# Collecting the tokens of an expert group already turned, with the first group's collection split in two

### What does this kernel compute?

```python
def _merge_and_ffn(x, o_a, o_b, ...):
    mixed = g_a * (o_a @ w_proj_a) + g_b * (o_b @ w_proj_b)
    h = x + mixed @ w_out
    return h + _hier_moe(_rmsnorm(h, ln2_g), ...)

def _hier_moe(xn, ...):          # t: 264 rows of 1024
    ...                          # combine: the two weights of each token, else 0
    for g in range(N_GROUPS):    # D_EXPERT = 256
        hid = silu(einsum('nd,edf->nef', t, w_gate[g])) * einsum('nd,edf->nef', t, w_up[g])
        y = y + einsum('nef,efd->nd', hid * combine[:, g, :, None], w_down[g])
```

### What was edited?

The rows `x2_rows` are stored with their 1024 columns regrouped (column p*8+c goes to c*128+p), so that VectorE reads with a stride of 8 elements in `gained`. A quad's collection uses 128 columns of `x2_rows` as the stationary side and `into` as the moving side, so that the result is already turned: 8 blocks of three products. The transposes and their wait are gone, and ScalarE and VectorE each copy one bank straight to `xgT`. For the first quad, `gate_up(0)` stands between the two halves of the collection; in quad 0, the collection for quad 1 stands behind `gate_up(1)`, in the others ahead of it. VectorE's copy for the next quad comes behind its gating product.

```diff
@@ -1158,24 +1157,17 @@
             last.then_inc(s_rank, 1)
             pe.wait_ge(s_x2, 3)
 
-            def collect(i):
-
-                for half in range(2):
-                    for t, (_, n) in enumerate(TILES):
-                        if half == 0:
-                            pe.wait_ge(s_into, i * 3 + (t + 1))
-                        last = nc.tensor.matmul(PS[:, half, :], into[0:n, t, :], x2_rows[t][0:n, half * 512:(half + 1) * 512],
-                                                start=(t == 0), stop=(t == 2))
+            def collect(i, halves=(0, 1)):
+
+                for half in halves:
+                    for d in range(4 * half, 4 * half + 4):
+                        for t, (_, n) in enumerate(TILES):
+                            if d == 0:
+                                pe.wait_ge(s_into, i * 3 + (t + 1))
+                            last = nc.tensor.matmul(PS[:, half, d % 4 * QUAD:(d % 4 + 1) * QUAD],
+                                                    x2_rows[t][0:n, d * P:(d + 1) * P], into[0:n, t, :],
+                                                    start=(t == 0), stop=(t == 2))
                     last.then_inc(s_xg, 1)
-
-            def turn(i):
-
-                pe.wait_ge(s_xg0, i + 1)
-                pe.wait_ge(s_xg1, i + 1)
-                for c in range(KC):
-                    last = nc.tensor.transpose(PS[:, c // 4, c % 4 * QUAD:(c % 4 + 1) * QUAD],
-                                               xg.rearrange("p h n -> p (h n)")[:, c:D:KC], ident)
-                last.then_inc(s_gtr, 1)
 
             def gate_up(half, b=0):
                 for d in range(4 * half, 4 * half + 4):
@@ -1243,10 +1235,14 @@
                 if not isinstance(i, int) or i:
                     returned(i)
                 turn_back(i)
-                collect(i + 1)
+                first = isinstance(i, int) and i == 0
+                pe.wait_ge(s_xg1, i + 1)
+                if not first:
+                    collect(i + 1)
                 pe.wait_ge(s_second, i * 128 + 128)
                 gate_up(1).then_inc(s_gu, 1)
-                turn(i + 1)
+                if first:
+                    collect(i + 1)
                 turn_hid(i)
                 begin(i + 1, b, use)
                 down(i)
@@ -1264,9 +1261,9 @@
                 pe.wait_ge(s_add, i * 6)
                 down(i)
 
-            collect(0)
-            turn(0)
+            collect(0, (0,))
             begin(0, 0, 0)
+            collect(0, (1,))
             quad(0, 1, 0)
             with pe.Fori(0, NQ // 2 - 1) as pair:
                 quad(pair * 2 + 1, 0, pair + 1)
@@ -1277,7 +1274,6 @@
 
             def overflow(t):
                 collect(t)
-                turn(t)
                 begin(t, 0, t - NQ // 2)
                 last_quad(t)
                 if t + 1 < NQX:
@@ -1609,11 +1605,7 @@
 
             def collected(i):
                 act.wait_ge(s_xg, i * 2 + 1)
-                nc.scalar.copy(xg[:, 0, :], PS[:, 0, :]).then_inc(s_xg0, 1)
-
-            def turned(i):
-                act.wait_ge(s_gtr, i + 1)
-                nc.scalar.copy(xgT.rearrange("p (b c) n -> p b (c n)", b=2), PS[:, 0:2, :]).then_inc(s_gT, 1)
+                nc.scalar.copy(xgT[:, 0:4, :].rearrange("p c n -> p (c n)"), PS[:, 0, :]).then_inc(s_gT, 1)
 
             def returning(i):
                 act.wait_ge(s_bt, i + 1)
@@ -1621,14 +1613,16 @@
 
             def quad(i, ahead):
 
+                first = isinstance(i, int) and i == 0
                 if ahead:
                     returning(i)
-                    collected(i + 1)
+                    if not first:
+                        collected(i + 1)
                 act.wait_ge(s_gu, i + 1)
                 nc.scalar.activation(act_e, PS[:, 2, 0:DE], ACT.Silu).then_inc(s_act, 1)
-                if ahead:
-                    turned(i + 1)
-                else:
+                if first:
+                    collected(i + 1)
+                if not ahead:
                     returning(i)
                 act.wait_ge(s_hT, i + 1)
                 nc.scalar.copy(hidT, PS[:, 2, 0:2 * P].rearrange("p (f m) -> p f m", f=2)).then_inc(s_hTc, 1)
@@ -1637,7 +1631,6 @@
 
             act.wait_ge(s_htc, 5)
             collected(0)
-            turned(0)
             act.preload_act_table(ACT.Silu)
             quad(0, True)
             with act.Fori(1, NQ - 1) as i:
@@ -1648,7 +1641,6 @@
 
             def overflow(t):
                 collected(t)
-                turned(t)
                 quad(t, False)
                 if t + 1 < NQX:
                     with act.If(n_extra > 4 * (t + 1 - NQ)):
@@ -2065,7 +2057,10 @@
             def gained(have, t, cols, landed=None):
                 n = TILES[t][1]
                 dve.wait_ge(s_hadd, have)
-                made = nc.vector.tensor_tensor(x2_rows[t][0:n, cols], x_rows[0:n, t, cols], g2_all[0:n, cols], ALU.mult)
+                by_part = lambda x: x.rearrange("n (p c) -> n c p", c=KC)
+                made = nc.vector.tensor_tensor(
+                    x2_rows[t][0:n, :].rearrange("n (c p) -> n c p", c=KC)[:, :, cols.start // KC:cols.stop // KC],
+                    by_part(x_rows[0:n, t, cols]), by_part(g2_all[0:n, cols]), ALU.mult)
                 if landed:
                     made.then_inc(landed, 1)
 
@@ -2217,7 +2212,7 @@
             dve.wait_ge(s_step, 1)
             def collected(i):
                 dve.wait_ge(s_xg, i * 2 + 2)
-                nc.vector.tensor_copy(xg[:, 1, :], PS[:, 1, :]).then_inc(s_xg1, 1)
+                nc.vector.tensor_copy(xgT[:, 4:8, :].rearrange("p c n -> p (c n)"), PS[:, 1, :]).then_inc(s_xg1, 1)
 
             slots_in(0)
             dve.wait_ge(s_gexp2, 2)
```

More of the change, by code:

```diff
@@ L316, in decoder_step @@
         y_sb = temp[:, 9216:9216 + D].rearrange("p (h n) -> p h n", h=2)
-        xg = temp[:, 10240:10240 + D].rearrange("p (h n) -> p h n", h=2)
         flat = rows_kva.rearrange("p t n -> p (t n)")
@@ L372, in decoder_step @@
         s_step = sem("s_step")
-        s_xg, s_xg0, s_xg1, s_half = sem("s_xg"), sem("s_xg0"), sem("s_xg1"), sem("s_half")
-        s_gtr, s_gT, s_gu, s_gexp2, s_act, s_hid, s_hT, s_hTc, s_down, s_y0, s_y1 = (sem(n) for n in (
-            "s_gtr", "s_gT", "s_gu", "s_gexp2", "s_act", "s_hid", "s_hT", "s_hTc", "s_down", "s_y0", "s_y1"))
+        s_xg, s_xg1, s_half = sem("s_xg"), sem("s_xg1"), sem("s_half")
+        s_gT, s_gu, s_gexp2, s_act, s_hid, s_hT, s_hTc, s_down, s_y0, s_y1 = (sem(n) for n in (
+            "s_gT", "s_gu", "s_gexp2", "s_act", "s_hid", "s_hT", "s_hTc", "s_down", "s_y0", "s_y1"))
         s_comb, s_add, s_fcomb, s_fadd = (sem(n) for n in ("s_comb", "s_add", "s_fcomb", "s_fadd"))
```

### What did one profiled run look like?

How to read it: one execution, slowest core, us unless ns; L and a number is a source line. 1 busy time by engine, 2 the same in 40 slices (tenths; PEclk the granted TensorE clock), 3 DMA queues, 4 the chain that set the end, 5 groups by cost and what they waited for, 6 DMA issues and landing times.

```text
span 665.2 us, 7517 instructions
## 1 busy us (share of the span) xinstructions
PE 565.6 (85%) x2900; PEld 321.2 (48%) x2900; DVE 371.8 (56%) x679; ACT 136.2 (20%) x267; POOL 130.1 (20%) x116
## 2 busy tenths in 40 slices
PE   2998899989999657988979998797998989888882
PEld 1875667877888524446458445332322323222220
DVE  4069999999999998820323144734442442414124
ACT  3014401125211144351610021110101011010102
POOL 1624431111111877772000000000000000000001
PEclk9999979999999577986989999799999999989997
DMA  8999769797873948999549982459999999999951
GB/s 321 409 360 331 289 216 346 291 402 273 299 269 128 381 151 317 411 421 400 208 127 400 388 351 95 159 202 420 419 420 420 420 419 421 420 421 421 415 235 68
DMA packets 66318, 213.81 MB, mean 321 GB/s; under 512 B 15380, under 2 KB 17956, under 8 KB 58093
## 3 DMA queue, kind: packets, MB, share of 16 engines
q1 hardware_dynamic: 52108, 137.46, 53.1%
q0 software_dynamic: 11392, 73.41, 28.7%
q10 hardware_dynamic: 2784, 2.51, 1.2%
HBM read 208.76 MB, written 4.60 MB: 321 GB/s over the span
## 4 chain that ended last, share of the span: by engine, by line
PE 45%; DVE 24%; SPq 10%; DMA 7%; ACT 5%; issue 4%; POOL 3%; ACTq 1%; DVEq 0%
PE PS L619 7%; SPq L469 7%; DVE arena L1734 6%; PE PS L1185 6%; DVE x_rows L1738 6%; PE PS L1167 5%; PE PS L1080 4%; PE PS L1095 4%; PE PS L1193 3%; DMA arena<-in_w_down 3%; PE PS L1233 3%; SPq L474 3%; DMA arena<-in_w_up 2%; POOL arena L549 1%; DMA temp<-in_cache_v_a,pads 1%
## 5 line engine op out<-in xcount | busy, mean ns | idle before, releaser
L619 PE MATMUL PS<-xT,arena 128*128 128x264 f32 x608 | 145.0, 397 | 1.1 <-ACT arena L1376 0.8
L619 PEld LDWEIGHTS PS<-xT,arena 128*128 128x128 f32 x608 | 116.5, 195 | 27.1 <-issue 5.7
L1734 DVE TENSOR_TENSOR arena<-arena,x_rows 128x2048 f32<-128x2048 f32 x32 | 73.1, 2283 | 19.9 <-ACT x_rows L1328 19.8
L1738 DVE TENSOR_REDUCE x_rows<-arena 128x32 f32<-128x2048 f32 x32 | 73.2, 2287 | 1.1
L549 POOL DMA_INDIRECT arena<-in_cache_k_b,unit_idx x32 | 44.6, 1395 | 139.0 <-DVE x_rows L1738 135.2
L1193 PE MATMUL PS<-temp 128*128 128x512 f32 (+1 forms) x96 | 48.8, 646 | 12.4 <-DVE temp L2261 8.2
L1185 PE MATMUL PS<-arena,temp 128*32 128x512 f32 x384 | 48.1, 646 | 9.1 <-DMA arena<-in_w_up 4.5
L609 POOL TENSOR_TENSOR small<-small,consts 128x1 f32<-128x1 f32 x3 | 2.6, 867 | 241.0 <-DVE small L2297 241.0
L2237 DVE TENSOR_TENSOR x_rows<-PS,x_rows 128x512 f32<-128x512 f32 (+1 forms) x48 | 32.9, 687 | 24.2 <-PE PS L1193 24.2
L549 POOL DMA_INDIRECT arena<-in_cache_v_b,unit_idx x32 | 35.1, 1097 | 28.2 <-PE PS L1025 12.4
L2261 DVE COPY temp<-PS 128x512 f32<-128x512 f32 x8 | 5.5, 692 | 55.0 <-PE PS L1233 55.0
(11 more groups left out here) (374 smaller groups left out, 812.8 us busy)
## 6 DMA issues: line engine op xcount, KB each, us to landing
arena<-in_w_down SPq DMA_DIRECT2D x32, 1024.0 KB, 15.8
arena<-in_w_gate SPq DMA_DIRECT2D x48, 512.0 KB, 13.2
arena<-in_w_up SPq DMA_DIRECT2D x48, 512.0 KB, 13.7
arena<-in_w_in SPq DMA_DIRECT2D x9, 2048.0 KB, 10.1
temp<-in_w_gate SPq DMA_DIRECT2D x12, 512.0 KB, 14.6
temp<-in_w_up SPq DMA_DIRECT2D x12, 512.0 KB, 14.8
temp<-in_w_out SPq DMA_DIRECT2D x1, 4096.0 KB, 15.3
x_rows<-in_x_prompt SPq DMA_DIRECT2D x2, 1024.0 KB
```

What stands on the lines that cost most here:

```text
L619: last = nc.tensor.matmul(PS[0:m, n % 2, 0:T], w[:, k, c0:c0 + m], xT[:, k, :], start=(k == 0), stop=(k == KC - 1))
L1734: nc.vector.tensor_tensor(k_ring[:, u], k_ring[:, u], q_all[:, b % 2:b % 2 + 1, :].to_broadcast([P, 4, H * HD]), ALU.mult).then_inc(s_mul, 1)
L1738: nc.vector.tensor_reduce(z_s[:, b, :].rearrange("p (h r) -> p r h", r=R)[:, 4 * u:4 * u + 4, :], k_ring[:, u].rearrange("p r (h d) -> p r ...
```

### How fast was the old version?

| what | value |
|---|---|
| time, median of three | 668.83 us |
| the profiled execution: its own time, and its span | 667.12 us, 665.2 us |
| busy share of the span: PE, DVE, ACT, POOL | 85%, 56%, 20%, 20% |
| HBM, mean over the span | 321 GB/s |
| DMA rate, 400 to 410, 410 to 420, 420 to 430, 430 to 440 us | 0, 290, 130, 29 GB/s |
| DMA rate, 440 to 450, 450 to 460, 460 to 620 us | 351, 419, 419 to 421 GB/s |
| granted TensorE clock (1.00 is 2.4 GHz), 410 to 420, 420 to 430, 430 to 440, 440 to 450 us | 0.75, 0.74, 0.83, 1.00 |
| one bank's copy, ScalarE (L1612) and VectorE (L2220) | 0.58 and 0.69 us |
| copy of both banks, ScalarE (L1616) | 1.01 us |
| sums of one quad's slots, VectorE (L2208 to L2214, 430.13 to 432.46 us) | 2.3 us |

### What happened to the run time?

New time over old: 1.0219, so slower.

The changed kernel took 683.07 us (median of 10 runs, 680.79 to 685.52) against 667.86 us for the kernel before (10 runs, 665.25 to 673.15). The ratio is 1.0219, with a 95% interval of 1.0191 to 1.0248: it is 15.2 us slower. The profiled execution has a span of 681.6 us, against 665.2 us.

A forecast was written before the change was run, and what follows sets the result against it. The prediction took the weight stream's DMA, restarted after the first quad's collection and first gate and up products, to bound the kernel. Restart -7, gaps +2, strided gain +0.3 us sum to -4.7: 664.1 us, range 660.5 to 667.8.

The forecast's parts named there:

- The frame of the argument: Whole kernel: from about 440 us the last weights DMA runs at full rate, so the end follows the weight stream's restart.
- twelve products of the transposes' shape, 0.14 us each: First quad's half collection before the restart: 0.14 us each at full clock, about twice at low, so 1.7 to 3.3 us.
- perhaps 4 if the clock rises earlier: First quad's first half of gate and up products: 5.0 us, perhaps 4; chain ends near 431, some 7 us earlier.
- 2 us of gaps in the stream: Behind the restart: second copy, slot sums, turning and quad 1's collection delay weight releases, giving back 2 us.
- Later quads lose a few microseconds of TensorE each, but DMA bounds them: Quads after the early ones: a few microseconds of TensorE each, with DMA as the bound; no term in the sum.
- The strided gain, 0.3 us: Last piece of the gain product, on the router's path: 0.3 us in the sum, growth up to 0.7 us.
- The strongest way to the other side: Gaps reach 5 us as TensorE's clock falls awaiting slot sums; strided gains cost 3 us: 670 us; slower's chance 0.06.

### Why was the prediction wrong?

The forecast was 664.1 us, faster; the kernel took 683.07 against 667.86 us. The frame of the argument held: the end follows the weight stream, and in the two profiled executions the last weights landed 15.1 us later of a span 16.4 us longer. What went into the frame was wrong.

**The main cause.** The collection by 24 products takes longer than what it replaces, and it stands where slots are released for the next weights. At full clock it took 8.44 us, against 5.93 us for the six products and 1.10 us for the eight transposes; the first half of the first quad's collection ran at half that clock. Most of the 15.2 us is lost in the first two quads, before the down weights of quad 1 (the second group of four experts) are released. The table counts from the beginning of the first collection, in one profiled execution of each kernel, with the difference to the kernel before in brackets; the last four kernels were timed beside a kernel before of 667.42 us:

| kernel | median time | down weights of quad 1 released after | last weights landed after |
|---|---|---|---|
| before | 667.86 us | 35.5 us | 221.2 us |
| changed | 683.07 us | 44.8 us (+9.3) | 235.8 us (+14.6) |
| turned collection, without the split order | 678.83 us | 42.6 us (+7.1) | 232.8 us (+11.5) |
| changed, with the slot sums ahead of VectorE's second copy | 675.96 us | 39.4 us (+3.9) | 228.5 us (+7.3) |
| changed, with the first two quads collected the old way | 673.52 us | 36.6 us (+1.1) | 226.3 us (+5.1) |
| changed, with only the later quads collected the old way | 676.76 us | 44.7 us (+9.2) | 231.4 us (+10.2) |

What is lost up to that release is still lost at the end. Where quads 2 to 7 use the turned collection, another 3.4 to 5.3 us go after it; where they are collected the old way, 1.0 us. The medians, whose intervals are wide, divide the loss alike: some 9 of the 15.2 us in the first two quads and some 6 in the later ones. The collection itself carries more than half: 11.4 us are left without the split order, and 8.5 us with it and the slot sums moved ahead. The split order, as it was built, adds some 4 us to the 11.4, which is less sure: the place of the slot sums behind VectorE's second copy costs 7.1 us, by which moving them and nothing else lowered the time, and the split itself saves 2.9.

**The step that failed: "twelve products of the transposes' shape, 0.14 us each".** A product of this shape is two records in the trace, and a transpose is one. The rows cited in the prediction already showed it: 12 records for six products, 8 for eight transposes. Half a collection is therefore 24 records, and it took 7.55 us at a granted clock of 0.50 (4.24 us at 1.00) where 1.7 to 3.3 were forecast; the whole one for quad 1 took 8.44 us where 3.3 were. At full clock a record of 128 columns took 0.176 us (8.44 / 48) and one of 512 columns 0.494 us (5.93 / 12): a quarter of the columns at 36% of the time, so that four small products cost 1.42 times one wide one.

**The clock: 5.0 us for the first half of the gate and up products, "perhaps 4 if the clock rises earlier".** It rose later. The kernel before was at full clock from about 425 us, in the middle of its wide products, to 432 us, and again from 435.5 us; in the changed kernel the granted clock was 0.50 until about 435 us, and the first half of the gate and up products took 6.15 us. So the weight stream restarted 0.9 us earlier, not 7. Behind the restart, TensorE waited 3.1 us for the slot sums, the clock fell to 0.50 in that wait, and the second half took 5.77 us. How much of the 15.2 us is the clock's stays open: idle products ahead of the collection did not hold it up (680.50 us), and the rows leave it some 5 us by estimate, 8.0 us of low clock in the changed kernel against 3.2 before.

**"2 us of gaps in the stream".** The places were named rightly and their size was wrong. The second-half weights of quad 1 were forecast to be released within about 10 us of the restart, and came after 14.0 us; the down weights came 16.3 us after those, where 9.5 had been the measure, because the 8.44 us of the collection stand between. From 450 to 500 us the transfers fell 5.5 MB short of the full rate of 420 GB/s, which is 13.1 us. Moving the slot sums ahead of VectorE's second copy, and nothing else, brought the 14.0 us down to 8.6 and the time to 675.96 us: VectorE had been idle for 14 us ahead of that copy.

**"Later quads lose a few microseconds of TensorE each, but DMA bounds them".** "Lose" stood for time saved; each quad took 2 us more instead, 28.4 against 26.4 us. The collection went from 5.93 to 8.44 us, and the stretch from the second half of the gate and up products to the next first half only from 2.46 to 2.00: the transposes and the copy of both banks are gone from it, but the silu, the gating product and the turning of its result, which had run beside them, remain. TensorE's period of 28.4 us is still below the some 30 us in which a quad's 12.6 MB pass at 420 GB/s. But by these figures it gains 1.6 us on the weight stream in a quad where it had gained 3.6, and it released the second-half weights of the last quad late as well. Even with the first two quads collected the old way they were released at 621.41 us instead of 618.16, and the stream lost 3.2 us there.

**The strided gain, 0.3 us.** The last piece took 1.12 us against 0.69, so 0.43 us: about right, and no main cause; the first collection began 0.6 us later than before (422.29 against 421.73 us).

**The strongest way to the other side**, 670 us by gaps of 5 us from the wait for the slot sums with a falling clock, named a wait and a falling clock that did occur. It was priced with the same count of records, and so came out far too small.

### What carries over to other kernels?

Count records, not products, when a row of one operation is used to price another: the same shape can be one record in one and two in the other, and here narrow records cost more for each column than wide ones. In a kernel whose end follows a weight stream, list for each buffer the release that refills it and the time until the stream runs dry; an earlier restart gains nothing when the next two releases move back behind it. A chain of waits that runs through TensorE to the end doesn't say that TensorE's periods are the loss: undo the change in one stretch at a time.

### What did the runs show of the hardware?

Rows of the changed kernel for the weight loads of its collections (min, median and max duration in ns):

```profile
L1167 PEld LDWEIGHTS PS<-temp,rows_vb x128: 186/189/333, 422.3 to 628.3; 128*128 128x128 f32 x128
...
L1167 PEld LDWEIGHTS PS<-temp,obT x128: 181/184/333, 423.4 to 629.0; 8*128 8x128 f32 x128
```

A third of the 24 products are over only 8 rows, and their weight loads take as long as those over 128 rows: 184 ns against 189. The Trainium skill, "TensorE: Matmul & The Clock Gate", Step-by-step, says that the time of a weight load goes with the column count and that the row count doesn't matter; this trace agrees, with those two numbers.

The granted clock did not rise while narrow products ran without a pause: in the kernel without the split it was 0.50 (1.2 GHz) through the 15.03 us of the 48 records, and rose in the gate and up products behind them, which are 512 columns wide. In the kernel before, with six products of 512 columns, it rose to 1.00 (2.4 GHz) at about 425 us, while they ran. With idle wide products ahead of the collection it fell from 1.00 to 0.50 as the collection began, after 1.4 us in which TensorE had idled, with narrow and with wide products alike; the wide ones were at 1.00 again from about 423 us, the narrow ones were not. In later quads the same 48 records ran at 1.00 between wide products. What the clock goes by was not tried further.

VectorE's gain product with a stride of 8 elements on its inputs took 1.12 us for 512 columns and 2.03 for 1024, against 0.69 and 1.23 with adjacent elements. The Trainium skill, "SBUF — State Buffer", Door 1, says that each access that crosses to a new 16-byte line pays a penalty; a stride of 32 bytes crosses at each element, and the direction agrees.
